# Two Strassen weight sums from one 1024-column VectorE instruction

## What was changed

S3 is computed first. Then one instruction of 1024 columns adds A22, read twice, to the two neighbours A21 and S3: S1 = A21 + A22 and S2 = S3 + A22. U and D lie side by side for it, in each of the three sets of places. The low part of B, which overwrites A22, comes behind that instruction; S4 stays as it was. A group signals three sums in place of four.

```diff
-            {"A": Place("w0a", 2, o, o + 2 * HS), "U": Place("w0u", 1, o + 4 * HS, None),
-             "B": Place("w0b", 1, o + 5 * HS, o + 6 * HS), "C": Place("w0c", 2, o + 7 * HS, o + 9 * HS),
+            {"A": Place("w0a", 2, o, o + 2 * HS), "U": Place("w0u", 1, o + 10 * HS, None),
+             "B": Place("w0b", 1, o + 4 * HS, o + 5 * HS), "C": Place("w0c", 2, o + 6 * HS, o + 8 * HS),
              "D": Place("w0d", 2, o + 11 * HS, o + 13 * HS)},
...
+        UP_DIFFS = (at("w0ud", [P, 3 * KH, P], F32, o + 10 * HS), at("w1ud", [P, 3 * KH, P], F32, REM),
+                    at("wfud", [P, 3 * KH, P], F32, B0))
+        for places, up_diffs in zip((*W_PLACES, FIRST_PLACE), UP_DIFFS):
+            places["U"].raw = up_diffs[:, 0:KH, :]
+            places["D"].raw = up_diffs[:, KH:, :]
...
             elif name == "C":
-                act.wait_ge(p_sum, 4 * g + 3)
+                act.wait_ge(p_sum, 3 * g + 2)
             else:
-                act.wait_ge(p_sum, 4 * g + 4)
+                act.wait_ge(p_sum, 3 * g + 3)
...
-            s1, s2 = place["C"].raw[:, 0:KH, :], place["C"].raw[:, KH:, :]
+            s12 = place["C"].raw[:, :, :].rearrange("p (o k) n -> p o (k n)", o=2)
+            s2 = place["C"].raw[:, KH:, :]
+            up_diff = (UP_DIFFS[2] if g == 0 else UP_DIFFS[b])[:, 0:2 * KH, :].rearrange("p (o k) n -> p o (k n)", o=2)
+            a22 = place["B"].raw[:, :, :].rearrange("p (o k) n -> p o (k n)", o=1)
             s3, s4 = place["D"].raw[:, 0:KH, :], place["D"].raw[:, KH:, :]
             for step in steps:
                 if step == 0:
                     dve.wait_ge(p_up_in[b], 32 * (g // 2 + 1))
-                    if g:
-                        dve.wait_ge(*free_pair[g, "C"])
-                    else:
-                        dve.wait_ge(c_out, 64)
-                    nc.vector.tensor_tensor(s1, place["U"].raw[:, :, :], place["B"].raw[:, :, :],
-                                            ALU.add).then_inc(p_sum, 1)
-                elif step == 1:
                     dve.wait_ge(p_gate_in[b], 16 * (g // 2 + 1))
                     if g:
                         dve.wait_ge(*free_pair[g, "D"])
+                    else:
+                        dve.wait_ge(c_out, 64)
                     nc.vector.tensor_tensor(s3, place["U"].raw[:, :, :], a11, ALU.subtract).then_inc(p_sum, 1)
-                elif step == 2:
-                    dve.wait_ge(p_sum, 4 * g + 1)
-                    nc.vector.tensor_tensor(s2, s1, a11, ALU.subtract).then_inc(p_sum, 1)
+                elif step == 1:
+                    dve.wait_ge(p_sum, 3 * g + 1)
+                    if g:
+                        dve.wait_ge(*free_pair[g, "C"])
+                    nc.vector.tensor_tensor(s12, up_diff, a22.to_broadcast([P, 2, KH * P]),
+                                            ALU.add).then_inc(p_sum, 1)
                 else:
-                    dve.wait_ge(p_sum, 4 * g + 3)
+                    dve.wait_ge(p_sum, 3 * g + 2)
                     nc.vector.tensor_tensor(s4, a12, s2, ALU.subtract).then_inc(p_sum, 1)
...
             dve.wait_ge(p_high, 4 * g + POS[name])
-            dve.wait_ge(p_sum, 4 * g + (1 if name == "B" else 4))
+            dve.wait_ge(p_sum, 3 * g + (2 if name == "B" else 3))
...
                         hidden(g - 1)
                     if more:
+                        dve_pair_low(dve, g + 1, "B")
                         dve_pair_sums(dve, g + 1, (2,))
-                        dve_pair_low(dve, g + 1, "B")
-                        dve_pair_sums(dve, g + 1, (3,))
```

More of the change, by code:

```diff
@@ L1131, in dve_fast @@
                         if u == M - 2:
-                            dve_pair_sums(dve, g + 1, (0, 1, 2))
+                            dve_pair_sums(dve, g + 1, (0, 1))
                             dve_pair_low(dve, g + 1, "B")
-                            dve_pair_sums(dve, g + 1, (3,))
+                            dve_pair_sums(dve, g + 1, (2,))
                         else:
@@ L2296, in _ @@
                 elif m == M - AHEAD:
-                    dve_pair_sums(dve, 0, (0, 1, 2))
+                    dve_pair_sums(dve, 0, (0, 1))
                     dve_pair_low(dve, 0, "B")
-                    dve_pair_sums(dve, 0, (3,))
+                    dve_pair_sums(dve, 0, (2,))
                 elif m == M - AHEAD + 1:
```

## The computation

```python
D_MODEL, SEQ, DEPTH, DEC_BATCH, DEC_SEQ = 1024, 512, 2, 8, 4
D_FF = ((8 * D_MODEL // 3 + 255) // 256) * 256        # 2816
def swiglu_ffn(h, w_gate, w_up, w_down):
    return (jax.nn.silu(h @ w_gate) * (h @ w_up)) @ w_down
...
    for i in range(DEPTH):
        x = x + 0.5 * swiglu_ffn(rms_norm(x, norm_ffn_pre[i]), ffn_w_gate[i, 0], ffn_w_up[i, 0], ffn_w_down[i, 0])
        h = rms_norm(x, norm_mix[i])
...
        x = x + y
        x = x + 0.5 * swiglu_ffn(rms_norm(x, norm_ffn_post[i]), ffn_w_gate[i, 1], ffn_w_up[i, 1], ffn_w_down[i, 1])
    return rms_norm(x, norm_final), jnp.stack(new_conv), jnp.stack(new_gla)
```

## The kernel as it stood

| what | value |
|---|---|
| median time of 3 runs | 2095.28 us (2094.37 to 2096.44) |
| span of the profiled execution | 2093.6 us, 37489 instructions |
| mean granted TensorE clock of that execution | 0.988 of full speed |
| TensorE products busy | 2026.0 us, 97% |
| VectorE busy | 1266.5 us, 60% |
| ScalarE busy | 766.0 us, 37% |
| chain that ended last | TensorE 91%, VectorE 4%, ScalarE 2% |

### Its profile

How to read it: one execution, slowest core, us unless ns; L and a number is a source line. 1 busy time by engine, 2 the same in 40 slices (tenths; PEclk the granted TensorE clock), 3 DMA queues, 4 the chain that set the end, 5 groups by cost and what they waited for, 6 DMA issues and landing times.

```text
span 2093.6 us, 37489 instructions
## 1 busy us (share of the span) xinstructions
PE 2026.0 (97%) x15845; PEld 1966.9 (94%) x15845; DVE 1266.5 (60%) x1727; ACT 766.0 (37%) x1187; POOL 133.3 (6%) x146
## 2 busy tenths in 40 slices
PE   8999999999895999999899999999999999999997
PEld 8999999988595999999899999999997999999997
DVE  4575432387687984897889469753455754444332
ACT  5222222232243551553255335423433442222222
POOL 2000001100021000001200000032000210000000
PEclk9999999999997999999999999999999999999999
DMA  5333223354221333233133323333224432233322
GB/s 150 89 90 89 82 86 90 95 143 130 77 81 36 97 112 89 83 101 111 41 101 102 99 78 97 95 91 85 79 71 124 124 109 83 87 90 90 94 84 79
DMA packets 352733, 195.49 MB, mean 93 GB/s; under 512 B 9596, under 2 KB 346718, under 8 KB 352588
## 3 DMA queue, kind: packets, MB, share of 16 engines
q1 hardware_dynamic: 346348, 185.10, 30.6%
q10 hardware_dynamic: 4560, 4.82, 0.8%
q0 software_dynamic: 1696, 3.73, 0.6%
HBM read 177.29 MB, written 8.05 MB: 89 GB/s over the span
## 4 chain that ended last, share of the span: by engine, by line
PE 91%; DVE 4%; ACT 2%; issue 1%; DMA 1%; SPq 0%; DVEq 0%
PE ps L669 49%; PE ps L817 22%; PE ps L881 13%; PE ps L680 2%; PE ps L1627 1%; PE ps L1908 1%; PE ps L1636 1%; DVE w_lo L654 1%; DVE cv L2237 0%; DMA pin<-in_gla_onorm_g 0%; DVE odd_sum L2237 0%; PE ps L1759 0%; DMA st<-in_state_gla 0%; PE ps L1751 0%; ACT w_hi L644 0%
## 5 line engine op out<-in xcount | busy, mean ns | idle before, releaser
L669 PE MATMUL ps<-xg_hi,w_hi 128*128 128x272 f32 x2000 | 415.9, 289 | 1.1 <-DVE tb L2254 0.7
L669 PE MATMUL ps<-xg_lo,w_hi 128*128 128x272 f32 x2000 | 411.4, 287 | 0.0
L669 PE MATMUL ps<-xg_hi,w_lo 128*128 128x272 f32 x2000 | 411.3, 287 | 0.0
L654 DVE TENSOR_TENSOR w_lo<-w_raw,w_hi 128x1024 fp32r<-128x1024 f32 (+1 forms) x193 | 240.2, 1244 | 153.3 <-ACT w_hi L644 153.1
L644 ACT ACTIVATE w_hi<-w_raw 128x1024 fp32r<-128x1024 f32 (+1 forms) x193 | 200.6, 1040 | 340.2 <-DMA w_raw<-in_ffn_w_down 164.1
L669 PEld LDWEIGHTS ps<-xg_hi,w_hi 128*128 128x128 f32 x2000 | 312.4, 188 | 4.1 <-issue 1.6
L669 PEld LDWEIGHTS ps<-xg_lo,w_hi 128*128 128x128 f32 x2000 | 313.7, 188 | 0.0
L669 PEld LDWEIGHTS ps<-xg_hi,w_lo 128*128 128x128 f32 x2000 | 312.4, 189 | 0.0
L669 PE MATMUL ps<-h_hi,w_hi 128*128 128x272 f32 x852 | 176.3, 288 | 0.6 <-DVE x L2526 0.6
L669 PE MATMUL ps<-h_lo,w_hi 128*128 128x272 f32 x852 | 175.4, 287 | 0.0
L669 PE MATMUL ps<-h_hi,w_lo 128*128 128x272 f32 x852 | 175.2, 287 | 0.0
(11 more groups left out here) (462 smaller groups left out, 4618.3 us busy)
## 6 DMA issues: line engine op xcount, KB each, us to landing
w_raw<-in_ffn_w_gate SPq DMA_DIRECT2D x44, 512.0 KB, 3.7
w_raw<-in_ffn_w_up SPq DMA_DIRECT2D x44, 512.0 KB, 3.7
w_raw<-in_ffn_w_down SPq DMA_DIRECT2D x32, 512.0 KB, 3.9
w_raw<-in_gla_w_in SPq DMA_DIRECT2D x25, 512.0 KB, 3.7
w_raw<-in_conv_w_pw SPq DMA_DIRECT2D x24, 512.0 KB, 4.0
w1a_raw<-in_ffn_w_gate SPq DMA_DIRECT2D x22, 512.0 KB, 3.8
w0a_raw<-in_ffn_w_gate SPq DMA_DIRECT2D x22, 512.0 KB, 3.9
u_shift<-uext SPq DMA_DIRECT2D x112, 66.0 KB, 2.0
```

The costliest lines, as they stand in the source:

```text
L654: nc.vector.tensor_tensor(w_lo[n % RING][:, 0:nk, 0:P], w_raw[n % RING][:, 0:nk, 0:P], w_hi[n % RING][:, 0:nk, 0:P].bitcast(F32), ALU.subt ...
L669: last = nc.tensor.matmul(ps[:, 2 * pair + c, 0:HALF], w[r][:, k, 0:P], a[:, k0 + k, c * HALF:(c + 1) * HALF], start=(k0 + k == 0 and w is ...
```

## Forecast, written ahead of the run

TensorE was taken to set the time in the two fast feed-forward parts, at 10.59 us a group; losses of 1.8 and 1.4 us per half over two parts made 6.4 us, giving 2101.7 us, range 2097.0 to 2105.5.

## On the chip

Change in run time: +0.44%.

| | before | after |
|---|---|---|
| median of 5 runs each | 2095.37 us (2094.37 to 2096.44) | 2104.19 us (2102.90 to 2108.73) |
| ratio of the times | | 1.0044, 95% interval 1.0029 to 1.0059 |
| span of the profiled execution | 2093.6 us | 2101.3 us |
| VectorE busy | 1266.5 us | 1263.1 us |
| TensorE clock, mean granted | 0.988 | 0.988 |

What follows compares the result with a forecast made beforehand.

Steps and rivals of the forecast that it cites:

- the order would outweigh the saved work: VectorE's round in the fast feed-forward parts: hidden comes later, saved work turns into waiting, round grows from 10.32 to about 10.97 us.
- The size of the delay: Hidden product on VectorE: starts 0.65 us later, 1.22 less 0.69 plus 0.12 for the wide sum's wait on S3.
- the merging saves work: VectorE's sums: two of 0.69 us become one of about 1.22 us, so busy time gains a little.
- The sum: Two fast feed-forward parts: about 1.8 us lost in a first half, 1.4 in a second; 2 x 3.2 = 6.4 us.
- a first half loses more because its lead starts smaller: First halves of the fast parts: VectorE's lead starts a little smaller, loss about 1.8 us against some 1.4 in second.
- The way to the other side: Not slower, about 2097 us, if the wide sum's dependence costs nothing and the lead absorbs most of the lag.
- The rivals: Other causes of the loss, named for the experiments without chances: wide instruction itself, operand read twice, new places of the weights.

## Looking back

### Why the prediction was right

**The main cause.** The kernel became slower by a ratio of 1.0044 (1.0029 to 1.0059; medians 2095.37 and 2104.19 us) because the wide sum, the new instruction of 1024 columns, waits for S3 and stands ahead of the hidden product (of the gate and up outputs of the group before), where S1 and S3 stood before, and so starts that product 0.66 us later in VectorE's round. ScalarE rounds hidden first and B, the lower up block, behind it. So the delay reached the split of B on VectorE (the subtraction that makes B's low part), and VectorE's idle time there rose from 0.64 to 1.25 us in each round. VectorE's round, from one split of A to the next, grew from 10.32 to 10.98 us, past the 10.59 us that TensorE needs for a group. When VectorE's lead, the time from the end of A's split to A's first use, had fallen to 0.14 us, TensorE waited for the split of A in every group that was left. With hidden put back ahead of the wide sum, and all else of the change kept, the kernel took 2096.89 us against 2096.63 for the kernel before in the same series of runs. With B rounded ahead of hidden on ScalarE, and nothing else of the change altered, it took 2096.57 us.

**That the order would outweigh the saved work.** The forecast let busy time fall and the round grow, and both happened: VectorE's busy time fell by 3.4 us, and its idle time before the split of B rose from 24.7 to 46.8 us. Moving S2 ahead of hidden in the kernel before, with no wide instruction and no new places, made it slower by a ratio of 1.0020 (1.0009 to 1.0032) with the same idle 1.24 us. In the profiles that order costs 5.0 of the 7.0 us; the other 2.0 come from the wide sum in that place, which holds hidden back about 0.06 us longer in each round.

**The size of the delay.** It was taken as 0.65 us: 1.22 less 0.69, plus 0.12 for the dependence of the wide sum on S3. Hidden began 0.66 us later (1.86 us after the round's first sum in place of 1.20). The wide sum took 1.225 us and began 0.72 us after S3, where independent sums of 512 columns begin 0.60 apart. The round came to 10.98 us against a forecast of 10.97. S3 and the wide sum take 0.72 + 1.14 = 1.86 us of starts, where three sums of 512 columns take 1.81 (measured in the kernel before with S2 alone moved ahead of hidden); that is nearly the difference to the round of 10.92 us of that kernel.

**That the merging saves work.** The forecast counted recorded durations, two of 0.69 us against one of 1.22. The Trainium skill, page VectorE: DVE Perf Modes, section on the TRN2 errata, gives an fp32 tensor_tensor add of N elements as (N + 151)/0.96 ns, a fixed part that a merged instruction pays once. The trace agrees: 684 ns for 512 columns (691 by the formula) and 1225 for 1024 (1224). But in a queue it is starts that count, and by these nothing was saved to turn into waiting. Two independent sums cost 2 x 0.60 = 1.20 us, the wide one 1.14 plus 0.12 for its dependence, 1.26. With the waits gone, a free round takes 9.64 us (measured with B rounded first). In the kernel before the wait put B's split 1.33 us behind the start of S2 in place of 0.60, so without it its round would take about 10.32 - 0.73 = 9.59 us. That is an estimate from these rows, not a run.

**The sum.** Each of the two parts runs its 22 groups in two halves. The forecast was a loss of 1.8 us for a first half and 1.4 for a second, 6.4 in all. The profile shows 1.94 and 1.56, 7.0 in all: the lead ran out after five groups in the first half and seven in the second, and then each group took 10.97 us in place of 10.59. The forecast let the lead start a second half at about 1.6 us and fall to nothing; it started at 1.73 and fell to 0.14, which always stays between the split and the first use. That a first half loses more because its lead starts smaller held too: it started at 1.32 us. The predicted time of 2101.7 us lies 2.5 us under the median. Of that, 0.6 us is this term, and 1.2 us is that the profiled execution (2102.99 us) was so much faster than the median. The rest is not in the products of these halves, and what it is made of was not settled. The forecast of 6.4 us more lies within the interval of the measurement, 6.1 to 12.4.

**The way to the other side.** It was said that the lead might absorb most of the lag if the dependence cost nothing, at about 2097 us. The kernel before with S2 alone moved ahead of hidden comes near this case: its hidden is 0.61 us late, where the wide sum without the dependence would make it about 0.54 (0.66 less 0.12). A group still began every 10.92 us, and 2 x (1.45 + 1.06) = 5.0 us were lost. While VectorE's round is the longer one the lead only falls within a half, so a lag of some tenths in each group uses it up.

**The rivals.** The new places of the weights alone, in the kernel before, took 2096.86 us against 2096.63 (ratio 1.0000, 0.9988 to 1.0012). The operand read twice costs next to nothing either: the wide sum took 1225 ns, a split of 1024 columns 1219.

### What to carry to other kernels

Where an engine prepares work beside the one that sets the time, judge a merged instruction by where it stands in its engine's order: it can delay a small instruction on which another engine's queue is waiting. Compare the round, work and waits together, with the round of the engine that sets the time; here 0.66 us more in a round that had 0.27 to spare cost 7 us over 44 groups, although the engine was only 60% busy over the whole kernel. The cure is often order alone, as when the small instruction, or a rounding that is ready, goes first. The Trainium skill, page Perfetto Trace Analysis, section Optimizing Scalar/DVE Operations, says that breaking up instructions may let work finish sooner where VectorE or ScalarE is not saturated but causes bubbles on other engines; here the unmerged sums do so only with S2, the third of them, behind the hidden product. With S2 ahead of it they lost time as well (2100.01 us), and the merged sum behind hidden lost none (2096.89, both against 2096.63).

### What was not expected of the hardware

The short waits did not cost TensorE its clock. From 725 to 780 us of the kernel after, where it waits once in each group, it was granted 1.00 of full speed (2.4 GHz), and a product took 0.29 us on both sides of the gap ahead of 725.66 us, but for the first one behind it (0.36). After the long gap of 7.70 us that ended at 657.26 us it was granted 0.50 (1.2 GHz) until 660.2, and products began 0.23 us apart, against 0.126 in the unbroken pieces (116.53 us for 924). The kernel before has the same gap, so this is no part of the loss.

The same lower level is the main reason why a first half is longer per group, which the forecast read without its cause. TensorE stood idle for 4.45 us ahead of 670.78 us, was granted 0.50 until 674.10, and its first group took 12.15 us (670.78 to 682.93) in place of 10.59. That slow group, longer than VectorE's round of 10.98, is what gave VectorE the lead of 1.32 us with which a first half goes on.
